# One more pair of up-projection tiles by seven products, and the sums of its inputs made two units earlier

## The edit

`SINGLE`, the number of tiles computed as single units, goes from 6 to 4. Tiles 4 and 5 become a pair, so that a layer has nine pairs instead of eight, and the first pair is the ninth unit of the layer instead of standing behind the first group's down-projection. The four input sums, their high parts and their low parts move: sum k is made at the end of unit 2k, and its low part at the end of unit 2k+1 (before: at the end of tile k+1's `u` unit, and ahead of the gated product of its `v` unit).

```diff
-SINGLE = 6
+SINGLE = 4
@@ ScalarE, ffn
                     elif kind == "v":
                         if j < SINGLE:
                             smooth(j)
-                            if 1 <= j <= KT // 2:
-                                input_sums_hi(j - 1)
                         elif j % 2 == 0:
                             smooth(j)
                             smooth(j + 1)
@@
                         if g == len(GROUPS) - 1 and j < KT - 4:
                             squares(u, j)
+                    if i < KT and i % 2 == 0:
+                        input_sums_hi(i // 2)
                 layer_norm(2 * layer + 1, ub + N_FFN - 4)
@@ VectorE, ffn
                         for v in weights_at(u):
                             weights_lo(v)
-                        if j < SINGLE and 1 <= j <= KT // 2:
-                            input_sums_lo(j - 1)
                         dve.wait_ge(gel, jj + 1)
                         wait_full(u)
@@
                         if layer == 0 and g == 0 and j == 0:
                             lambda_rows()
-                    if kind == "u" and 1 <= j <= KT // 2:
-                        input_sums(j - 1)
+                    if i < KT:
+                        if i % 2 == 0:
+                            input_sums(i // 2)
+                        else:
+                            input_sums_lo(i // 2)
```

## What the kernel has to compute

```python
def _conv_ffn(x, buf, w_up, conv_w, conv_b, w_down):
    u, v = jnp.split(x @ w_up, 2, axis=-1)          # x: 592 tokens x 1024, w_up: 1024 x 5632
    uc, new_buf = _causal_dwconv(u, buf, conv_w, conv_b)   # width 3, causal
    h = jax.nn.gelu(uc.astype(jnp.float32)) * v.astype(jnp.float32)
    return h.astype(x.dtype) @ w_down, new_buf.astype(buf.dtype)

# in _trunk, for each layer:
f, nb = _conv_ffn(x, buf_ffn[layer], p['w_ffn_up'][layer], p['ffn_conv_w'][layer],
                  p['ffn_conv_b'][layer], p['w_ffn_down'][layer])
x = _layernorm(DEEPNORM_ALPHA * x + f, p['ln_ffn_g'][layer], p['ln_ffn_b'][layer])
```

## The kernel as it stood

| | |
|---|---|
| median of 3 runs | 1403.54 us (1403.23 to 1403.97) |
| the profiled execution | 1403.54 us, span 1401.7 us, granted TensorE clock 0.998 |
| TensorE matmul busy | 1379.5 us (98%), 10052 matmuls |
| VectorE busy | 948.8 us (68%), 1531 instructions |
| ScalarE busy | 679.1 us (48%), 1097 instructions |
| GpSimd busy | 98.3 us (7%) |
| chain that ended last | PE 93%, DVE 4%, ACT 1%, issue 1% |

### Its profile

How to read it: one execution, slowest core, us unless ns; L and a number is a source line. 1 busy time by engine, 2 the same in 40 slices (tenths; PEclk the granted TensorE clock), 3 DMA queues, 4 the chain that set the end, 5 groups by cost and what they waited for, 6 DMA issues and landing times.

```text
span 1401.7 us, 24899 instructions
## 1 busy us (share of the span) xinstructions
PE 1379.5 (98%) x10052; PEld 1354.4 (97%) x10052; DVE 948.8 (68%) x1531; ACT 679.1 (48%) x1097; POOL 98.3 (7%) x114
## 2 busy tenths in 40 slices
PE   7999999999999999999999999999999999999996
PEld 7999999999999999999999999999999999999996
DVE  5656575665787667735775778888774686367755
ACT  5443544444574245423553578646652454235534
POOL 0010100000310000000000310023200000000002
PEclk9999999999999999999999999999999999999999
DMA  8141232315212323222233222222223233313312
GB/s 308 61 124 61 74 96 78 93 49 165 79 69 72 94 76 106 80 87 76 76 107 106 77 75 61 65 75 87 76 72 95 76 106 91 89 62 94 94 56 84
DMA packets 37378, 125.19 MB, mean 89 GB/s; under 512 B 4368, under 2 KB 6672, under 8 KB 37008
## 3 DMA queue, kind: packets, MB, share of 16 engines
q1 hardware_dynamic: 34272, 113.78, 25.6%
q0 software_dynamic: 2560, 8.91, 2.4%
q10 hardware_dynamic: 432, 0.91, 0.2%
HBM read 115.96 MB, written 7.63 MB: 88 GB/s over the span
## 4 chain that ended last, share of the span: by engine, by line
PE 93%; DVE 4%; ACT 1%; issue 1%; DMA 0%; DVEq 0%; SPq 0%; ACTq 0%
PE PS L720 29%; PE PS L721 28%; PE PS L722 28%; PE PS L1033 1%; PE PS L890 1%; PE PS L899 1%; DVE Y L1868 1%; PE PS L905 1%; PE PS L849 1%; DVE Y L1856 1%; PE PS L870 1%; PE PS L879 1%; PE PS L883 0%; DMA raw<-weights 0%; PE PS L819 0%
## 5 line engine op out<-in xcount | busy, mean ns | idle before, releaser
L720 PE MATMUL PS<-xhi,whi 128*128 128x296 f32 (+1 forms) x1856 | 565.3, 305 | 7.8 <-DVE wlo L1579 7.6
L721 PE MATMUL PS<-xlo,whi 128*128 128x296 f32 (+1 forms) x1856 | 554.7, 299 | 0.0
L722 PE MATMUL PS<-xhi,wlo 128*128 128x296 f32 (+1 forms) x1856 | 553.8, 298 | 0.0
L720 PEld LDWEIGHTS PS<-xhi,whi 128*128 128x128 f32 x1856 | 351.5, 189 | 11.0 <-issue 8.2
L721 PEld LDWEIGHTS PS<-xlo,whi 128*128 128x128 f32 x1856 | 351.8, 190 | 1.3
L722 PEld LDWEIGHTS PS<-xhi,wlo 128*128 128x128 f32 x1856 | 350.7, 189 | 0.0
L720 PE MATMUL PS<-hhi,whi 128*128 128x296 f32 (+2 forms) x864 | 258.2, 299 | 0.4 <-DVE Y L1793 0.4
L721 PE MATMUL PS<-hlo,whi 128*128 128x296 f32 (+2 forms) x864 | 257.1, 298 | 0.0
L722 PE MATMUL PS<-hhi,wlo 128*128 128x296 f32 (+2 forms) x864 | 256.4, 297 | 0.0
L1533 DVE TENSOR_TENSOR wlo<-raw,whi 128x1024 fp32r<-128x1024 f32 (+1 forms) x160 | 193.9, 1215 | 69.0 <-ACT whi L1067 65.8
L1067 ACT ACTIVATE whi<-raw 128x1024 fp32r<-128x1024 f32 (+1 forms) x160 | 165.6, 1039 | 92.2 <-PE PS L722 87.3
(11 more groups left out here) (268 smaller groups left out, 1759.8 us busy)
## 6 DMA issues: line engine op xcount, KB each, us to landing
raw<-weights SPq DMA_DIRECT2D x182, 512.0 KB, 3.6
raw<-weights SPq DMA_DIRECT2D x16, 384.0 KB, 3.0
Y<-xT SPq DMA_DIRECT2D x8, 296.0 KB, 3.7
yT<-Y SPq DMA_DIRECT2D x16, 144.0 KB, 1.8
CH<-consts SPq DMA_DIRECT2D x1, 2080.0 KB, 13.6
S<-s_hgrn POOLq DMA_DIRECT2D x4, 512.0 KB, 4.8
S<-s_ret POOLq DMA_DIRECT2D x4, 512.0 KB, 6.2
hgrn_out<-S POOLq DMA_DIRECT2D x4, 512.0 KB, 4.8
```

The lines of the kernel that those rows point to most:

```text
L720: pe.matmul(dst, wh, h, start=first, stop=False, skip_group_check=onto)
L721: pe.matmul(dst, wh, lo, start=False, stop=False, skip_group_check=onto)
L722: return pe.matmul(dst, wl, h, start=False, stop=last, skip_group_check=onto)
```

## A guess before measuring

The prediction took TensorE to bound the stretch, with VectorE close behind. It summed 1403.5 - 3.2 saved + 22 of stalls in two layers = 1422, said 1421 us because some waits may overlap, range 1414 to 1427.

## Timing with the edit

Slower: a run takes 2.5% more time than it did.

The changed kernel takes 1438.82 us (1438.04 to 1439.53), against 1403.56 us before beside it: ratio 1.0251, 95% interval 1.0233 to 1.0269. It is slower by 35.3 us, and the time lies above the predicted range. The profile after is of an execution of 1440.1 us, 1.3 us above that median.

A forecast was written before the change was run, and what follows sets the result against it.

The forecast's parts named there:

- The saving: Up-projection tiles 4 and 5 of each layer: 12 fewer matmuls, 1.6 us a layer, 3.2 us in all, on TensorE's path.
- The place of the stall: At the early pair, the ninth unit: TensorE wants all input sums at 434.2 us; it stalls 9.3 to 12.5 us a layer.
- the hand-over term: VectorE's last low part: up to 1.7 us sooner if its waits fill, or some 1.5 later with more hand-overs to ScalarE.
- The added work of 10.9 us: VectorE ahead of the last low part: fourth sum 2.0, low part 1.6, gated product 2.8, pair's weights 6.9; two low parts go.
- the 2.8 us that the prediction gave the last gated product: VectorE ahead of the last low part: the last gated product, which ended at 437.15 us, counted as 2.8 us of added work.
- the early end of what the prediction allowed: Last low part on VectorE: ends near 445.2 us, up to 1.7 us sooner if VectorE's waits of this stretch fill.
- the 1 us taken off for overlapping waits: Sum for both layers: 1422 us, lowered to 1421 because some of the waits may overlap.
- The strongest way to a faster kernel: VectorE's and ScalarE's waits absorb the added work, TensorE never stalls, only the saving stays: 1400.3 us; chance of faster 0.06.

## Afterwards

### Why the prediction was right in its cause and wrong in its size

**The main cause.** The change makes a pair of tiles 4 and 5 so early that TensorE's second product of it waits for the low part of the last input sum. VectorE has that part ready at 451.1 us, and TensorE would need it at 434.0 us: 17.2 us late in layer 0. With the input sums left out the same kernel took 1400.11 us, without any wait there. With ScalarE's high parts made later, and on top of that the last sum's low part moved ahead of 4.1 us of other VectorE work, the second product started at 440.2 us instead of 443.6 and the time fell from 1424.95 to 1416.85 us.

**The saving was right.** The prediction priced the 12 matmuls saved in a layer at 1.6 us, 3.2 in all. Without the input sums the kernel was 3.2 us faster than before.

**The place of the stall was right, and its size was not.** The prediction said that TensorE wants all sums at 434.2 us and gets them near 445.2, a stall of 11 us, between 9.3 and 12.5. It was 17.2. The step that failed is the hand-over term. The added work of 10.9 us ahead of the last low part was right, but for the waits between VectorE and ScalarE the prediction allowed at most 1.5 us more, and thought that the added work might even fill some of them. They grew from 7.0 us to 13.5, by 6.5 us. Of these, 0.8 stood already in the 2.8 us that the prediction gave the last gated product, which hold its wait of 0.83 us. So 434.3 + 10.9 + 5.7 = 450.9, against 451.1 measured.

**Why the waits grew.** The change puts the high part of a sum on ScalarE at the end of the `u` unit, ahead of the next weight tile and the GeLU. ScalarE executes in program order; it stood up to 6.75 us until VectorE had finished the convolution and the sums, and only then made what VectorE needed next. The prediction's sum follows VectorE's order and has no term for ScalarE's. With ScalarE's high parts made behind the gated product's, and all else as in the change, the last low part ended at 443.5 us, which is the early end of what the prediction allowed (445.2 less 1.7), and the kernel took 1424.95 us instead of 1438.82: 13.9 of the 35.3 us, and inside the predicted range. With the sums moved but no additional pair (six single tiles) the kernel lost 12.0 us, and with the later high parts only 3.0. The Trainium skill, page "PSUM — Partial Sum Buffer", section "Engine vs sequencer instructions", says that the queues of ScalarE and VectorE are strict FIFO; the trace agrees, with the weight tile at 414.51 us starting behind the two high parts of a sum, for the first of which ScalarE had stood 4.08 us.

**Waits of TensorE ahead of the pair.** The prediction spoke of one stall. There were four in layer 0, 2.13, 1.25, 1.41 and 9.88 us. They are the same lateness: TensorE has two pairs of accumulators, and when ScalarE and VectorE empty them late, TensorE is held up on the way to the pair. Their 14.7 us and the 1.5 us lost by a half clock from 409.3 to 412.7 us (15 matmuls in 3.6 us instead of 2.1) are 16.2 of the 17.2 us.

**A term that was left out: the clock.** TensorE's granted clock was half when it resumed and stayed so for 5.9 us, 2.7 us lost in layer 0. In layer 1, 18 matmuls from 1067.08 to 1071.57 us took 4.5 us instead of 2.4 and lost 2.1. With TensorE kept at work on repeated products during the wait the clock stayed full, and the profiled span was 5.2 us shorter; the medians differ by 3.5 us with overlapping intervals, so this term's price in the time is not settled. The Trainium skill, page "TensorE: Matmul & The Clock Gate", section "What's actually happening", puts it so that the default state is throttled and activity releases the throttle; the trace agrees, with the clock at 0.50 from 444 to 456 us around the idle stretch and 1.00 while TensorE was fed.

The sum as it should have stood, for layer 0: 17.2 of lateness, 2.7 of half clock, less 1.6 saved, 18.3 us. The trace has the same: an instruction of ScalarE in the next mixer (L1484) starts at 873.53 us instead of 855.35, 18.2 us later. Both layers together lost 36.6 us, the difference of the two profiled spans (1438.3 and 1401.7). Against the forecast of 1421 us, the lateness of 17.2 us instead of 11 makes about 12.4 us for two layers and the clock 4.8, and the 1 us taken off for overlapping waits did not come.

**The other side.** The strongest way to a faster kernel was said to be that waits absorb the added work. They did not: VectorE's waits grew by 6.5 us. ScalarE was busy 48% of the span before and after, and yet its place in the order lengthened the path.

### What to carry to other kernels

Saving matmuls pays only as far as the operands of the cheaper form are ready; work ahead of the new deadline is counted on the engine that makes them, in its program order, and every crossing to another engine in that stretch is followed in that engine's order too. An engine that is half idle can still hold up the path, when an instruction that waits for a late result stands ahead of one that is needed early. Moving such an instruction behind the needed ones gave back 13.9 us here without taking any work away, and putting the awaited result ahead of work that is needed only later gave 8.1 more, in part because TensorE's clock came back sooner after the shorter wait.

### What the runs showed of the hardware that was not expected

In layer 0 the granted clock fell 2.1 us after TensorE had stopped at 441.3 us, and came back 5.9 us after it had resumed. In layer 1 of the same execution, with a wait as long (9.91 us), it fell 4.1 us after TensorE had stopped at 1057.2 us and came back 4.4 us after it had resumed at 1067.1. So waits of the same length cost different amounts, 2.7 and 2.1 us beyond the wait.

After a wait of 2.13 us that ended at 408.5 us the clock also was at half, from 409.3 to 412.7 us, while TensorE was already at work again. In the run with TensorE fed at the pair, the same wait of 2.13 us was followed by no fall; that came only behind the next wait, which was 2.80 us instead of 1.25. The early half clock cost nothing of its own there: in both runs TensorE starts again after the second wait 9.59 us after it did so after the first (408.51 and 418.10 us, 408.00 and 417.59 us). What TensorE did not lose by the clock, it waited longer for VectorE.
